# Layer 0's sample rows inside the loop over the prompt pairs, four samples side by side on 32-column groups

## The diff under test

The sample rows of layer 0 become steps inside `attend`. TensorE takes a step after the scores of a pair (`ROWS_AT`, the keys are the pair's number k) or after its last values (`VALUES_AFTER`, the keys are u). VectorE and ScalarE have steps of the same name by k: VectorE masks at k=1 and 14, inverts the sums at 18 and makes the rest of a weight chunk at 29; ScalarE exponentiates at 2 and 15, copies turned tiles at 4, 17 and 19, and makes the head of that weight chunk at 28.

Four samples work side by side: each has a group of 32 columns of the array and 32 rows of PSUM (`psf[32 * g:32 * g + 32, ...]`), with the even samples first and the odd ones in the same groups behind them. There are 16 products of 8 columns for the new keys and 16 of 256 columns for the memory keys in "first", 16 of 512 columns in each of "even" and "odd", 8 of 256 columns for each of two items of memory values, and 36 of 256 columns for each of two sets of four samples' values. The mask is now added by VectorE from `scs`, and no product adds it. PSUM columns 1024 to 2047 belong to the rows until pair 21 (`FIRST_WIDE`); so all pairs with at most 256 keys use the other half, one after the other.

The ring has a table of slots for layer 0. SyncE issues all 16 paged items and reads the page numbers of samples 0, 2, 4, 6 and 1 once, ahead of the first page, and uses them for keys and values. After the loop, 8 products turn the results back (`rows_finish`), VectorE places them with 16 small copies (`rows_store`), and the head and rest of each of the 8 output tiles are made for all 520 columns at once; the output product waits tile by tile (`o_split`). Layer 1 does what it did.

```diff
--- before
+++ after
+    placed_in = [0, 1, 0, 1, 2, 3, 4, 5, 0, 1, 2, 3, 4, 5, 0, 1, 2, 3, 4, 0, 1, 2]
...
-        for first in range(0, NSAMP, per):
+        for first in (0, 2, 4, 6, 1, 3, 5, 7) if kind == "a" else range(0, NSAMP, per):
             r = len(items)
-            slot = r if kind == "idx" else (r - 2) % SLOTS
+            slot = placed_in[r] if layer == 0 else (r - 2) % SLOTS
             dmas = per * NPAGE if kind in ("idx", "a") else 1
...
+
+                one = u < len(pairs[0]) and q["cols"] <= 256
+                q.update(u=u, s_at=[h * 1024 if wide else (0 if one else (u % 2) * 1024) + h * 512 for h in range(2)],
                          p_at=[(u % 2) * 1536 + h * 768 if wide else (u % 3) * 1024 + h * 512 for h in range(2)],
-                         s_range=(0, 2048) if wide else ((u % 2) * 1024, (u % 2) * 1024 + 1024),
+                         s_range=(0, 2048) if wide else (0, 1024) if one else
+                         ((u % 2) * 1024, (u % 2) * 1024 + 1024),
...
+        ROWS_AT = {0: "first", 3: "turn_mem", 6: "even", 13: "odd", 16: "turn", 18: "turn_new"}
+        VALUES_AFTER = {20: ("mem", 0), 21: ("mem", 1), 23: ("a", 0), 30: ("a", 1)}
+        FIRST_WIDE = next(q["u"] for q in pairs[0] if q["cols"] > 256 and q["u"] % 2)
...
                 for it in items:
-                    if (it["kind"], it["what"], it["layer"]) != (kind, what, layer) or it["r"] in BY_SCALAR:
+                    if (it["kind"], it["what"], it["layer"]) != (kind, what, layer):
                         continue
+                    if kind == "a":
+                        numbers = kept[it["first"]] if it["first"] in kept else page_numbers(sp, it)
...
-            for what in ("key", "value"):
-                for kind in ("mem", "a"):
-                    ring_loads(kind, what, 0)
+            ring_loads("mem", "key", 0)
+
+            for it in items_of("a", "key", 0)[0:KEPT]:
+                kept[it["first"]] = page_numbers(sp, it)
+            ring_loads("a", "key", 0)
+            ring_loads("mem", "value", 0)
+            ring_loads("a", "value", 0)
...
+                if q["u"] == FIRST_WIDE:
+                    pe.wait_ge(rows_copied, 3)
...
+                    if u in VALUES_AFTER:
+                        rows_weigh(o_at + 2 * P, *VALUES_AFTER[u])
...
                         scores(us[k + ahead], layer)
+                    if n == 0 and layer == 0 and k in ROWS_AT:
+                        rows_step(ROWS_AT[k])
...
+            def rows_step(what):
+
...
+                elif what in ("even", "odd"):
+                    four = items_of("a", "key", 0)[0:4] if what == "even" else items_of("a", "key", 0)[4:8]
+                    pe.wait_ge(rows_copied, 1)
+                    for it in four:
+                        pe.wait_ge(r_loaded[it["slot"]], it["loaded"])
+                    for p in range(2):
+                        for j in range(2):
+                            for g, it in enumerate(four):
+                                at = p * 256 + it["first"] * 32
+                                paged = slot(it["slot"]).rearrange("q (g p c) -> q g p c", g=NPAGE, p=2)
+                                mm = pe.matmul(psf[32 * g:32 * g + 32, 1024 + 512 * j:1536 + 512 * j], qa[:, at:at + 32],
+                                               paged[:, 4 * j:4 * j + 4, p, :], start=(what == "even" and p == 0),
+                                               stop=(p == 1), skip_group_check=True)
+                                if p == 1 and j == 1:
+                                    mm.then_inc(r_used, 1)
+                elif what == "turn_mem":
+                    pe.wait_ge(rows_exp, 1)
...
+                    mm.then_inc(r_used, 1)
+                else:
+                    four = items_of("a", "value", 0)[4 * n:4 * n + 4]
+                    pe.wait_ge(rows_copied, 3)
+                    for it in four:
+                        pe.wait_ge(r_loaded[it["slot"]], it["loaded"])
+                    for g in range(4):
+                        pe.matmul(psf[32 * g:32 * g + 32, at:at + 256], arown[:, 32 * g:32 * g + 32], a_vs[:, :], start=True,
+                                  stop=False)
+                    for i in range(NPAGE):
+                        for g, it in enumerate(four):
+                            mm = pe.matmul(psf[32 * g:32 * g + 32, at:at + 256], arowt[:, i, 32 * g:32 * g + 32],
+                                           slot(it["slot"])[:, i * 256:(i + 1) * 256], start=False, stop=(i == NPAGE - 1))
+                            if i == NPAGE - 1:
...
+            def rows_finish():
+
+                for n in range(4):
+                    for p in range(2):
+                        at = 1024 * (1 - n // 2) + 512 * p + 240 * (n % 2)
+                        mm = pe.transpose(psf[:, at:at + P], rows_out[:, n, p * P:(p + 1) * P], ident[:, :])
+                mm.then_inc(rows_back, 1)
...
+                def o_split(kt):
+                    pe.wait_ge(ot_head, M["ot0"] + kt + 1)
+                    pe.wait_ge(ot_rest, M["ot0"] + kt + 1)
+
+                if M["layer"]:
+                    o_split(nk)
+                else:
+                    pe.wait_ge(rows_stored, 1)
...
                     product(two_banks(4 * (m % 2)), tile_of(wh, n % 2, m % per, per), tile_of(wl, n % 2, m % per, per),
-                            by_halves(acth), by_halves(actl), nk).then_inc(done, 1)
+                            by_halves(acth), by_halves(actl), nk, o_split if m == M["layer"] == 0 else None)\
+                        .then_inc(done, 1)
...
+                elif k == 17:
+                    act.wait_ge(rows_turned, 2)
+                    act.activation(arowt[:, 0:4, :], ps[:, 2, :].rearrange("p (i r) -> p i r", r=P), ACT.Copy)
+                    act.activation(arowt[:, 4:8, :], ps[:, 3, :].rearrange("p (i r) -> p i r", r=P), ACT.Copy)\
+                       .then_inc(rows_copied, 1)
+                elif k == 19:
+                    act.wait_ge(rows_turned, 3)
+                    act.activation(arown[:, :], ps[0:NSAMP, 2, 0:P], ACT.Copy).then_inc(rows_copied, 1)
+                elif k == 28:
+                    weight_head(0, 0)
...
+                    if u in VALUES_AFTER:
+                        kind, n = VALUES_AFTER[u]
+                        dve.wait_ge(rows_turned, 3)
+                        dve.wait_ge(rows_inverse, 2)
+                        inv = rs[:, 8:9] if kind == "mem" else rs[:, 9:10]
+                        dve.tensor_scalar(rows_out[:, n + (2 if kind == "a" else 0), :], psf[:, o_at + 2 * P:o_at + 4 * P],
+                                          inv, None, ALU.mult)
...
+            def rows_step(k):
+
+                if k == 1:
+                    dve.wait_ge(r_used, items_of("mem", "key", 0)[-1]["r"] + 1)
+                    chain(dve.tensor_scalar(mrow[:, :], psf[:, 1536:1536 + MEM], 1.0, TAKEN, ALU.mult, ALU.max,
+                                            accum_out=rs[:, 0:1]))
+                    chain(dve.tensor_tensor_reduce(arow[:, PAST:COLS_A], psf[:, 1024:1024 + NSAMP], scs[:, PAST:COLS_A], 1.0, NEG,
+                                                   ALU.add, ALU.max, rs[:, 1:2]))
+                    settle()
+                    dve.tensor_scalar(rs[:, 2:3], rs[:, 0:1], -SCALE, None, ALU.mult).then_inc(rows_masked, 1)
+                elif k == 14:
+                    dve.wait_ge(r_used, items_of("a", "key", 0)[-1]["r"] + 1)
+                    chain(dve.tensor_tensor_reduce(arow[:, 0:PAST], psf[:, 1024:2048], scs[:, 0:PAST], 1.0, NEG, ALU.add,
+                                                   ALU.max, rs[:, 4:5]))
+                    settle()
+                    chain(dve.tensor_tensor(rs[:, 5:6], rs[:, 4:5], rs[:, 1:2], ALU.max))
+                    settle()
+                    dve.tensor_scalar(rs[:, 6:7], rs[:, 5:6], -SCALE, None, ALU.mult).then_inc(rows_masked, 1)
+                elif k == 18:
+                    dve.wait_ge(rows_exp, 2)
+                    dve.reciprocal(rs[:, 8:9], rs[:, 3:4]).then_inc(rows_inverse, 1)
+                    dve.reciprocal(rs[:, 9:10], rs[:, 7:8]).then_inc(rows_inverse, 1)
+                elif k == 29:
+                    split(mixers[0]["out_chunk"])
```

More of the change, by code:

```diff
@@ L331, in nrows @@
         def nrows(kind):
-            return ROWS_A if kind == "a" else ROWS_4
+            return ROWS_4
         def row_tiles(kind):
-            if kind == "a":
-                return [(i * P, P) for i in range(NPAGE)] + [(PAST, NSAMP)]
             if kind == "b":
@@ L372, in out_done, with last_in_place, items_of, page_numbers @@
             return out_first, (0 if M["layer"] == 0 else 4) + m - m // per + 1
[L375 to L383 removed]
+        def last_in_place(layer, n):
+            return max(it["r"] for it in items if it["layer"] == layer and it["slot"] in (2 + n % 2, 4 + n % 2))
+        def items_of(kind, what, layer):
```

(27 more changed lines are left out.)

228 lines of the change are left out of this document (147 added, 81 removed).

## The computation

```python
def mixer_a_sample(p, kv_pool, kidx_pool, page_table):
    q, kv, iq, ik, iw, mq = prep_a(p, pos)              # 12 query heads, 4 key/value heads of 64
    sc = indexer_scores(iq, ik_all, iw, pos, ...)       # one score for each of 1025 tokens
    vals, idx = lax.top_k(sc, 256)                      # 256 of them are attended to
    phys = page_table[..., ip // PAGE_SIZE]             # 8 pages of 128 tokens for each sample
    o = gqa_sparse_attend(q, kv_sel, jnp.isfinite(vals))
def mem_attention(q, mem_kv):                           # 4 heads over 256 memory tokens of each sample
    s = jnp.einsum('bthd,bmhd->bhtm', q, mem_kv[:, :, 0]) * ATTN_SCALE
    return jnp.einsum('bhtm,bmhd->bthd', softmax(s), mem_kv[:, :, 1])
ys = ys + jnp.concatenate([os_, mem_attention(mqs, cache_mem_kv[i])], axis=-1) @ w_out
```

## The kernel as it stood

| what | value |
|---|---|
| median of 3 runs | 2313.43 us |
| the profiled execution | 2310.98 us |
| its span, first to last instruction | 2309.2 us |
| mean granted TensorE clock | 0.972 |
| TensorE busy | 2193.3 us (95%) |
| VectorE busy | 1016.8 us (44%) |
| ScalarE busy | 706.3 us (31%) |
| GpSimd busy | 335.5 us (15%) |

### Profiler output for the unedited kernel

One profiled execution on the slowest core, in us unless ns is written; L12 is line 12 of the kernel. 1 busy time (PEld: TensorE's weight loads), 2 busy tenths in 40 slices (PEclk: granted clock), 3 DMA queues, 4 the chain that ended last, 5 costly groups with the idle time before them and its releaser, 6 DMA issues.

```text
span 2309.2 us, 43183 instructions
## 1 busy us (share of the span) xinstructions
PE 2193.3 (95%) x17517; PEld 2047.3 (89%) x17517; DVE 1016.8 (44%) x1445; ACT 706.3 (31%) x879; POOL 335.5 (15%) x301
## 2 busy tenths in 40 slices
PE   6999999989679899999999999999997899999997
PEld 6999999959445499999999999999995569999997
DVE  7433334558982253333345333335533244333334
ACT  5332223321343133322234332224224323322222
POOL 2110011314231011100111110011512111100111
PEclk9999999989779999999999999999999999999998
DMA  6224423213303532233234223324234132223222
GB/s 228 102 89 151 148 92 116 93 40 137 95 1 128 165 110 96 82 137 132 84 111 174 91 96 125 117 70 156 95 105 168 40 104 84 91 82 100 91 75 71
DMA packets 60068, 246.58 MB, mean 107 GB/s; under 512 B 8642, under 2 KB 30538, under 8 KB 42930
## 3 DMA queue, kind: packets, MB, share of 16 engines
q1 hardware_dynamic: 52322, 207.07, 26.7%
q10 hardware_dynamic: 7632, 37.92, 4.6%
HBM read 234.67 MB, written 34.80 MB: 117 GB/s over the span
## 4 chain that ended last, share of the span: by engine, by line
PE 86%; DVE 5%; issue 4%; ACT 2%; POOL 1%; ACTq 1%; DMA 1%; SPq 0%; DVEq 0%; POOLq 0%
PE ps L541 76%; PE ps L749 1%; PE ps L913 1%; PE ps L851 1%; POOL tg L1874 1%; PE ps L768 1%; DVE wl L1272 1%; PE ps L728 1%; PE ps L736 1%; PE ps L856 1%; DVE xl L1285 1%; ACT wh L990 1%; DVE a_sc L1696 1%; ACT pbuf L1129 0%; PE ps L820 0%
## 5 line engine op out<-in xcount | busy, mean ns | idle before, releaser
L541 PE MATMUL ps<-xh,wh 128*128 128x260 f32 x3296 | 666.4, 283 | 3.1 <-DVE tk L1707 1.6
L541 PE MATMUL ps<-xh,wl 128*128 128x260 f32 x3296 | 665.2, 283 | 0.0
L541 PE MATMUL ps<-xl,wh 128*128 128x260 f32 x3296 | 664.4, 283 | 0.0
L1272 DVE TENSOR_TENSOR wl<-raw,wh 128x2048 fp32r<-128x2048 f32 x181 | 420.9, 2326 | 360.4 <-ACT wh L990 360.4
L541 PEld LDWEIGHTS ps<-xh,wh 128*128 128x128 f32 x3296 | 509.6, 189 | 4.0 <-DVE tk L1707 1.7
L541 PEld LDWEIGHTS ps<-xh,wl 128*128 128x128 f32 x3296 | 509.3, 189 | 0.0
L541 PEld LDWEIGHTS ps<-xl,wh 128*128 128x128 f32 x3296 | 508.1, 189 | 0.0
L990 ACT ACTIVATE wh<-raw 128x2048 fp32r<-128x2048 f32 x181 | 344.8, 1906 | 354.4 <-PE ps L541 298.2
L541 PE MATMUL ps<-acth,wh 128*128 128x260 f32 x1600 | 323.4, 283 | 6.9 <-ACT acth L1233 4.3
L541 PE MATMUL ps<-actl,wh 128*128 128x260 f32 x1600 | 323.4, 283 | 0.0
L541 PE MATMUL ps<-acth,wl 128*128 128x260 f32 x1600 | 322.5, 283 | 0.0
(11 more groups left out here) (235 smaller groups left out, 1747.1 us busy)
## 6 DMA issues: line engine op xcount, KB each, us to landing
raw<-in_w_ffn_in SPq DMA_DIRECT2D x88, 1024.0 KB, 4.9
raw<-in_w_ffn_out SPq DMA_DIRECT2D x32, 768.0 KB, 4.3
raw<-in_w_ffn_out SPq DMA_DIRECT2D x32, 640.0 KB, 3.9
raw<-in_w_in_b SPq DMA_DIRECT2D x10, 1024.0 KB, 5.0
raw<-in_w_in_a SPq DMA_DIRECT2D x9, 1024.0 KB, 4.9
out_state<-in_state ACTq DMA_DIRECT2D x8, 1022.0 KB, 6.2
ring_w<-in_kpool SPq DMA_DIRECT2D x40, 128.0 KB, 2.1
raw<-in_w_mem SPq DMA_DIRECT2D x4, 1024.0 KB, 7.2
```

What stands on the lines that cost most here:

```text
L541: mm = pe.matmul(o, w(kt), moving, start=(kt == 0 and i == 0), stop=(kt == nk - 1 and i == 2))
L1272: dve.tensor_tensor(wl[:, n % 2, :], raw[:, n % 2, :], wh[:, n % 2, :].bitcast(F32), ALU.subtract)\
```

## On the chip

The edit saved 2.8% of the run time.

The changed kernel takes 2248.77 us (median of 4 runs, 2248.16 to 2249.18) against 2313.95 of the kernel before (4 runs, 2312.22 to 2315.49) in the same session: ratio 0.9718, 95% interval 0.9701 to 0.9735. The forecast was 2252.2 us in a range of 2240 to 2272. Its profiled execution took 2249.17 us, with a span of 2247.2 against 2309.2; the mean granted clock is 0.974 against 0.972.

What follows compares the result with a forecast made beforehand. TensorE, with 86% of the chain of waits, bounds the kernel through its start on layer 0's output product. 83.3 - 9.9 - 10.6 - 1.6 = 61.2 us saved gives a median of 2252.2 us, range 2240 to 2272.

Steps and rivals of the forecast that it cites:

- What goes: Layer 0's sample rows between loop and output product: 89.4 us leave their place, 83.3 us left as gain.
- VectorE's stretch: Pairs 0 to 20, where VectorE sets the pace: 9.9 us of the moved work comes back.
- first: TensorE's new-key and memory-key products at pair 0, in front of pair 3's scores: 2.5 us, bounds 0 and 5.
- even: Even samples' 16 key products on TensorE near 615 us, at full clock: costs 1.0 us beyond the slack.
- odd: Odd samples' 16 key products on TensorE near 644 us, at the lower clock: 2.0 us, bounds 0 and 4.
- TensorE's stretch: Later loop, paced by TensorE: 10.6 us for values and changes of form, 1.6 for page wait and ScalarE's head.
- ScalarE's head: Weight chunk's 1.91 us head on ScalarE at k=28: up to 1.6 us, in the same pairs as the page wait.
- Two abreast: Rival: only two column groups run side by side on TensorE; 15 us more, 2267; chance 0.12.
- One by one: Rival: column groups on TensorE do not overlap at all; 51 us more, 2303; chance 0.06.
- Slower than before: Rival: row products one by one and at the lower clock in the loop; 150 against 83.3 gained, 2380; chance 0.02.
- Late pages or a cold loop: Rival: SyncE's numbers come slower, or odd and first run at the lower clock; 6 to 12 us more; chance 0.18.
- Numbers read again: Case within the fourth rival: SyncE rereads page numbers for the values instead of keeping them; 8 us more.

Runs made afterwards that it cites:

- first profile: The changed kernel as first measured and profiled, against the kernel before: 2248.77 us, ratio 0.9718.
- second profile: The changed kernel run and profiled again without any edit: 2250.26 us, ratio 0.9718.
- experiment 4: Changed kernel with the weight split two steps later (head at step 30, rest at 31, instead of 28 and 29): 2248.58 us, ratio 0.9716.
- experiment 2: Changed kernel with the sample rows' products ordered in halves, first two column groups by turns, then the other two: 2257.30 us, ratio 0.9750.
- experiment 1: Changed kernel with the same products reordered, all of one sample's 32 columns before the next sample's: 2274.87 us, ratio 0.9827.
- experiment 5: Changed kernel with all row steps behind the loop, still four abreast, loads as in the changed kernel: 2327.29 us, ratio 1.0054.
- experiment 6: Changed kernel with the even samples' key products and first set of paged-value products done twice: 2256.27 us, ratio 0.9742.
- experiments 7 and 8: Changed kernel with later weight split and last three samples' numbers read ahead: 2247.58 us; then also earlier memory values and ScalarE released tile by tile: 2245.90 us.

## Afterwards

### Why the prediction was right

- *What goes.* Worked out: product 5.6 us after the rows' old start, 83.8 gained, less 0.5 behind it. Measured: 83.8 gained, 0.3 lost behind the product. Turning back 1.09 (1.2), copies 2.8 (2.8), head, rest and hand-overs 1.63 (1.6).
- *VectorE's stretch.* Forecast 9.9, measured 6.1 up to pair 20. "first" was put at 2.5 and cost nothing: its 3.1 us of products were covered, and pair 2 came 0.6 later, behind VectorE's own work at k=1. "even" was put at 1.0 and cost 1.2 in the first profile, nothing in the second, where the clock was full. "odd" was put at 2.0 and made pair 14 0.9 later: it ran at the lower clock for its first five rounds of four passes, as expected (starts 648.23, 649.09, 649.94), and lasted 5.7 us. The masking of k=14 made pair 15 1.5 later, as forecast; its 1024 columns with a maximum took 1.22 us (L1688). The last 2.0 came at pairs 19 and 20; 0.83 of them is the wait for ScalarE's last turned row (0.8 forecast).
- *TensorE's stretch.* Forecast 12.2 with page wait and split, measured 13.3: memory values 2.3 (forecast 1.8, 2.2 with the changes of form), the two sets of paged values 4.25 and 4.2 (4.2 each, with the changes of form), ScalarE's head 1.9 at pair 29, and 0.5 of waiting for a page at pair 30. The head cost a little more than its upper bound (1.6); the page wait 0.5 instead of 1.3, and experiment 4 shows that these are one term.
- *The rivals.* Two abreast: refuted by the starts in the profile and by experiment 2, which had to order it and then came to +7 to 9 us, below the 15 I gave it. One by one: experiment 1 reached 2275, not 2303, since groups overlap at their borders even in the worst order. Slower than before: it did not come by the road I gave (clock and one by one); experiment 5 shows another, by 0.5%: late pages with nothing beside them. Late pages or a cold loop: both in small, 0.5 and 1.4 us of waiting for pages in the two profiles and 1.6 us of clock, not the 6 to 12. Numbers read again: 11 us where I had put 8, and at the keys instead of the values.
- *The signs.* Four abreast, VectorE as the pace (69.8 of 75 us from 595 to 670) and the 5.6 us behind the loop came as told. "even" spans 3.6 us only where the clock is full. The longest new wait of TensorE inside the loop is not the one for a page: it is 2.63 us at 634.65, in front of scores that wait for VectorE's masking, the price of one half of PSUM. No pair came later by it.
- The time lies in the range (2240 to 2272) and 3.4 us under the forecast. The loop returned 2.7 us less than worked out, the mis-sized term being the cover: 2.5 for "first", of which nothing was paid, and 2.0 for "odd", of which 0.9 was. That the two profiled executions differ by 62.0 us, so near the 61.2, is in part luck: the 2.7 are nearly made up for by 2.05 us ahead of the loop and 0.3 behind the product, which no term of the sum foresaw.

Two things that look open can be read from the kept traces. What "odd" costs without VectorE's masking: pair 14 stands ahead of that masking and came 0.9 us later where "odd" lasted 5.7 us, 0.5 where it lasted 5.3 (second profile) and not at all in experiment 6, where it lasted 4.4; some 4.8 us are covered at this place. And the time ahead of the loop moves with the granted clock. Between the two profiles of the changed kernel 1.2 of 1.6 us come up from 513 to 514 us (clock 0.77 and 0.89 in the window from 505 to 520), between experiments 7 and 8 all of it in the first 21 us (0.88 and 0.93 in the first 25).

What stays open: why about four passes wait for each group; what the 1.1 us at pair 20 are; and what moves the part behind the output product, where the code is the same in all kernels, from 1505.4 to 1509.7 us between profiles.

### What to carry to other kernels

Count the rows of a serial tail twice: what they cost alone, and what they cost where another engine sets the pace. Here 90 us of rows came back as 19 in the loop; packed and left behind the loop they gained nothing, since nothing hid the loads that they waited for. Cover has a size at each place: beside VectorE's stretch 3 to 5 us of products in one step were nearly free, and what went beyond was paid in full. And where several samples use different column groups, let consecutive instructions go to different groups.

### What the runs showed of the hardware

- Four products on 32-column groups start within 0.02 us and run at the rate of one: 0.216 us for a round of 256 columns, 0.43 for 512 at full clock, 0.85 at the lower level.
- The order in the queue decides how many run abreast, but only beyond about four passes for a group: 16 passes a group in group order cost 12 steps each, 4 passes nothing extra (experiment 1); two groups after the other two take 28 rounds instead of 16 (experiment 2). A later pass on a free group then starts before earlier ones on a busy group (714.33 against 714.54).
- A change from 32 to 64 columns costs about 0.14 us: the 8 products (16 passes) of memory values are four rounds of 0.216, 0.86 us, and the next products start 1.00 us after their first (687.49 to 688.49).
- The same code met different granted clocks in different executions: 16 products of 512 columns took 5.34 us at 0.72 and 3.64 at 1.00.
- A page number costs SyncE 0.57 us (40 in the 22.8 us up to 590.25) and the issue of its transfer 0.5 (16 in 8.4); 16 issues with the numbers of one sample read between them take 14.0.
